# Third mixer: eight attention heads in pairs between dense chunks

**Trace summary.** One profiled execution on the slowest core, in us unless ns is written; L12 is line 12 of the kernel. 1 busy time (PEld: TensorE's weight loads), 2 busy tenths in 40 slices (PEclk: granted clock), 3 DMA queues, 4 the chain that ended last, 5 costly groups with the idle time before them and its releaser, 6 DMA issues.

```text
span 1293.2 us, 22298 instructions
## 1 busy us (share of the span) xinstructions
PE 1232.7 (95%) x8846; PEld 1137.3 (88%) x8846; DVE 525.3 (41%) x948; ACT 671.8 (52%) x920; POOL 959.6 (74%) x750
## 2 busy tenths in 40 slices
PE   4999999999889999999999988999998898999997
PEld 4988999999878999999978658999887776999985
DVE  4755242101673332012625435644204646464402
ACT  5565555433765555434453336566536555565541
POOL 4965879898716789897777326998895855898893
PEclk9999999999999999999989988999998998999999
DMA  6743445545412445455443204464453432455451
GB/s 259 239 170 111 155 160 198 193 164 195 163 66 99 171 160 197 177 180 215 150 172 119 98 33 146 180 225 169 176 213 131 160 134 98 175 216 191 173 191 33
DMA packets 33140, 208.69 MB, mean 161 GB/s; under 512 B 3432, under 2 KB 7656, under 8 KB 8472
## 3 DMA queue, kind: packets, MB, share of 16 engines
q1 hardware_dynamic: 29728, 199.22, 42.9%
q10 hardware_dynamic: 3320, 8.14, 1.9%
HBM read 206.29 MB, written 1.59 MB: 161 GB/s over the span
## 4 chain that ended last, share of the span: by engine, by line
POOL 55%; issue 24%; PE 17%; DVE 2%; ACT 1%; DMA 0%; POOLq 0%; DVEq 0%; SPq 0%; ACTq 0%
POOL w_lo L2343 55%; PE bank L283 5%; PE bank L284 5%; PE bank L285 5%; ACT w_hi L1051 0%; DMA raw<-stream 0%; DVE stats L1669 0%; ACT arena L1516 0%; PE bank L993 0%; ACT h L1149 0%; DVE bank L1683 0%; POOLq L2340 0%; PE bank L1008 0%; DVE arena L2283 0%; DVE stats L1677 0%
## 5 line engine op out<-in xcount | busy, mean ns | idle before, releaser
L2343 POOL TENSOR_TENSOR w_lo<-raw,w_hi 128x512 fp32r<-128x512 f32 x744 | 956.9, 1328 | 313.3 <-ACT w_hi L1051 313.2
L283 PE MATMUL bank<-xs_hi,w_hi 128*128 128x256 f32 x1648 | 475.3, 288 | 24.0 <-POOL w_lo L2343 18.2
L284 PE MATMUL bank<-xs_lo,w_hi 128*128 128x256 f32 x1648 | 471.9, 286 | 0.0
L285 PE MATMUL bank<-xs_hi,w_lo 128*128 128x256 f32 x1648 | 471.5, 286 | 0.0
L1051 ACT ACTIVATE w_hi<-raw 128x2048 fp32r<-128x2048 f32 x186 | 354.7, 1914 | 197.8 <-PE bank L285 161.2
L283 PEld LDWEIGHTS bank<-xs_hi,w_hi 128*128 128x128 f32 x1648 | 322.1, 195 | 30.5 <-issue 29.8
L284 PEld LDWEIGHTS bank<-xs_lo,w_hi 128*128 128x128 f32 x1648 | 322.1, 195 | 0.4 <-issue 0.2
L285 PEld LDWEIGHTS bank<-xs_hi,w_lo 128*128 128x128 f32 x1648 | 322.1, 195 | 0.0
L283 PE MATMUL bank<-hT_hi,w_hi 128*128 128x256 f32 x680 | 195.2, 287 | 1.0 <-issue 0.8
L285 PE MATMUL bank<-hT_hi,w_lo 128*128 128x256 f32 x680 | 192.8, 284 | 0.0
L284 PE MATMUL bank<-hT_lo,w_hi 128*128 128x256 f32 x512 | 144.9, 283 | 0.0
(11 more groups left out here) (321 smaller groups left out, 1403.2 us busy)
## 6 DMA issues: line engine op xcount, KB each, us to landing
raw<-stream SPq DMA_DIRECT2D x186, 1024.0 KB, 4.8
arena<-ln_rows ACTq DMA_DIRECT2D x4, 1024.0 KB, 5.9
arena<-vec_scratch ACTq DMA_DIRECT2D x8, 256.0 KB, 5.8
con<-consts SPq DMA_DIRECT2D x1, 1288.0 KB
h<-x SPq DMA_DIRECT2D x1, 1024.0 KB, 4.9
out<-h SPq DMA_DIRECT2D x4, 256.0 KB, 2.4
con<-pool_mat ACTq DMA_DIRECT2D x1, 768.0 KB, 8.5
vec_scratch<-vec_row ACTq DMA_DIRECT2D x1, 512.0 KB
```

Source lines behind the costliest of these rows:

```text
L283: mm(out, lh, rh, start=start, stop=False, skip_group_check=True)
L284: mm(out, lh, rl, start=False, stop=False, skip_group_check=True)
L285: return mm(out, ll, rh, start=False, stop=stop, skip_group_check=True)
L2343: ins = nc.gpsimd.tensor_tensor(w_lo[:, slot_c].rearrange("p a b -> p (a b)")[:, part], raw[:, slot_r, part], w_hi[:, slot_c].rearrange("p ...
```

**Old kernel.**

| | us |
|---|---|
| median of three runs | 1298.29 |
| the profiled execution | 1294.97 |
| its span | 1293.2 |
| TensorE busy in the span | 1232.7 (95%) |
| ScalarE, VectorE, GpSimd busy | 671.8, 525.3, 959.6 |
| 686 to 771 us (query-key chunks and heads): TensorE, VectorE, ScalarE, GpSimd busy | 80.55, 40.06, 28.97, 33.64; granted clock 0.90 |
| of these 717 to 771 us (the heads) | 49.80, 21.92, 17.69, 10.39; granted clock 0.87 |
| 790 to 920 us (in the feed-forward behind it) | 130.00, 66.24, 78.52, 114.49; granted clock 0.99 |

**Reference program.**

```python
def forgetting_attention(q, k, v, f_pre):
    F = jnp.cumsum(jax.nn.log_sigmoid(f_pre), axis=-1)
    # per block of queries
    logits = q @ k.T * d ** -0.5 + F[:, None] - F[None, :]
    logits = where(kpos <= qpos, logits, -inf)
    return softmax(logits) @ v

def even_mixer(x, w_in, b_in, ml_norm, w_out):
    u = x @ w_in + b_in
    mq, mk, mv, mo, mi, mf, fq, fk, fv, ff = split_sizes(u, ...)
    h_ml = sigmoid(mo) * head_norm(mlstm_chunkwise(mq, mk, mv, mi, mf), ml_norm)
    h_fx = forgetting_attention(fq, fk, fv, ff)
    return concatenate([h_ml, h_fx], -1) @ w_out
x = layer_norm(ALPHA * x + even_mixer(x, ...))
```

**Modification.** The weights of the four fox query-key chunks are laid out anew, so that each holds the queries and keys of one pair of heads. The heads run in pairs as in the first two mixers (`pair_scores`, `pair_turns`, `pair_values`), each between the halves of the next chunk. The final rows of h, the mLSTM result and the output pieces move to other steps; the attention results get a place of their own (`xf_hi`, `xf_lo`); eight banks rotate from step 1 on. `first_heads` (the first mLSTM scores) moves from ahead of the first `ev_mo` chunk to between its halves, and one output gate moves ahead of a square. The three `attention` functions go.

```diff
+        xf_hi, xf_lo = hT_lo[:, 0:4, :], hT_hi[:, 24:28, :]
...
-            def pair_scores(name, p, q, k):
+            def pair_scores(name, p, q, k, gate=None):
...
-                        last[e] = mm(o[e][:, t * T:(t + 1) * T], q(i)[:, t * P:(t + 1) * P], k(i), start=True, stop=True)
+                        last[e] = mm(o[e][:, t * T:(t + 1) * T], q(i)[:, t * P:(t + 1) * P], k(i), start=gate is None or t == 0,
+                                     stop=gate is None, skip_group_check=gate is not None)
+                if gate:
+                    for t in range(TT):
+                        for e in range(2):
+                            row, rows = gate(2 * p + e)
+                            last[e] = mm(o[e][:, t * T:(t + 1) * T], row, rows, start=False, stop=(t == 1), skip_group_check=True)
...
-            dense("ev_mo", 2, after=heads_between)
+            dense("ev_mo", 2, between=lambda i: first_heads() if i == 0 else None, after=heads_between)
...
-            dense("ev_fqk", 4, after=lambda i: variances() if i == 0 else factors() if i == 2 else None)
...
+            def fox_step(p):
+                if p < 4:
+                    evacuated(pe, ("ev_fqk", p))
+                    pair_scores("F", p, lambda i: half(ef, i)[:, 12 + i // 2, :], lambda i: half(ef, i)[:, 16 + i // 2, :],
+                                lambda i: (eye[0:12, 4 + i:5 + i].to_broadcast([12, P]), rowsE[0:12, 1, :]))
+                if p == 1:
+                    factors()
+                if p < 3:
+                    fox_tile(p + 1, 0)
+                elif p == 3:
+                    rows_of_h()
+                else:
+                    half_piece("ev_out", 0, 2, (xm_hi, xm_lo))
+                    half_piece("ev_out", 0, 3, (xm_hi, xm_lo))
+                if p >= 1:
+                    pair_turns("F", p - 1, 32)
+                if p < 3:
+                    fox_tile(p + 1, 1)
+                else:
+                    if p == 3:
+                        pe.wait_ge(S("xs_ready"), XS["ml"])
+                    half_piece("ev_out", 0, 4 * p - 12, (xm_hi, xm_lo))
+                    half_piece("ev_out", 0, 4 * p - 11, (xm_hi, xm_lo))
+                if p == 1:
+                    for t in range(TT):
+                        evacuated(pe, ("ev_fv", 0, t))
+                if p >= 1:
+                    pair_values("F", p - 1, 32, lambda i, s: ve[:, s, 512 + 64 * i:576 + 64 * i])
+            fox_tile(0, 0)
+            fox_tile(0, 1)
+            variances()
+            for p in range(5):
+                if p == 1:
+                    evacuated(pe, "m_rows")
+                    rotating[0] = 8
+                fox_step(p)
+            half_piece("ev_out", 0, 6, (xm_hi, xm_lo))
+            half_piece("ev_out", 0, 7, (xm_hi, xm_lo))
+            last_half("ev_out", 5, (xf_hi, xf_lo), "fx")
...
 # ScalarE
+            for p in range(6):
+                if p >= 2:
+                    pair_high("F", p - 2, xf_hi, 0)
+                if p < 4:
+                    pair_exps("F", p, 32)
...
+                if 1 <= p <= 4:
+                    pair_copies("F", p - 1, 32)
...
 # VectorE
+            for p in range(6):
+                if p >= 2:
+                    pair_low("F", p - 2, (xf_hi, xf_lo), 0)
+                if p < 4:
+                    pair_maxima("F", p, 32, lambda i: (1.0, cc("cmask", 512)))
...
+                if p < 3:
+                    fox_features(p + 1)
+                if p < 4:
+                    pair_probs("F", p, 32)
+                if p == 0:
+                    h_finals(0)
...
-        "ev_mo": by_output(mo), "ev_fqk": by_output(np.concatenate([fq, fk], 1)),
+        "ev_mo": by_output(mo), "ev_fqk": by_output(np.concatenate([x[:, P * n:P * n + P] for n in range(4) for x in (fq, fk)], 1)),
```

More of the change, by code:

```diff
@@ L466, in keep_gate_banks @@
                 gate_free[name] = fills[6:8]
[L468 to L501, removed]
             pe.wait_ge(S("base_loaded"), 32)
@@ L886, in factors, with first_heads @@
                     filled(last, ("mR", n))
[L888 to L895, removed]
+            def first_heads():
+                pe.wait_ge(S("rows_ready"), 1)
+                o = claim(pe, "g_cols")
+                for s in range(TT):
+                    last = nc.tensor.transpose(o[:, 4 * s:4 * s + 4], rowsE[0:4, 1, s * P:(s + 1) * P], eye[0:4, 0:4])
+                filled(last, "g_cols")
+                pe.wait_ge(S("mqk_ready"), 1)
+                scores(0)
+                scores(1)
             def heads_between(i):
@@ L905, in _ @@
             numerators(3)
-            dense("ev_fqk", 4, after=lambda i: variances() if i == 0 else factors() if i == 2 else None)
[L907 to L910, removed]
-                    for t in range(TT):
-                        s = slice(t * P, (t + 1) * P)
-                        last = nc.tensor.transpose(o[:, j * T + t * P:j * T + (t + 1) * P], h[:, 2 * n + j, s], eye)
-                filled(last, ("h_turn", n))
@@ L916, in ml_piece @@
[L916 to L926, removed]
@@ L927, in _, with fox_tile @@
-            last_half("ev_out", 5, (xs_hi[:, 4:8, :], xs_lo[:, 4:8, :]), "fx")
+            def fox_tile(n, j):
+                c = START["ev_fqk"] + n
+                hi, lo = chunk(c)
+                o = claim(pe, ("ev_fqk", n)) if j == 0 else bank[made[("ev_fqk", n)][0]]
+                s = slice(j * P, (j + 1) * P)
+                for k in range(8):
+                    last = three(o[:, j * T:(j + 1) * T], hi[:, k, s], lo[:, k, s], xs_hi[:, k, :], xs_lo[:, k, :],
+                                 start=(k == 0), stop=(k == 7))
+                if j == 1:
+                    used_up(last)
+                    filled_by_chunk(("ev_fqk", n), c)
@@ new lines, in rows_of_h @@
+            def rows_of_h():
+                pe.wait_ge(S("h_final"), 8)
+                for n in range(4):
+                    o = claim(pe, ("h_turn", n))
+                    for j in range(2):
+                        for t in range(TT):
+                            s = slice(t * P, (t + 1) * P)
+                            last = nc.tensor.transpose(o[:, j * T + t * P:j * T + (t + 1) * P], h[:, 2 * n + j, s], eye)
+                    filled(last, ("h_turn", n))
+            def fox_step(p):
[22 more added lines that the diff above has]
+                if p == 1:
+                    for t in range(TT):
+                        evacuated(pe, ("ev_fv", 0, t))
+                if p >= 1:
+                    pair_values("F", p - 1, 32, lambda i, s: ve[:, s, 512 + 64 * i:576 + 64 * i])
@@ L1175, in norm @@
                 high(3)
[L1177 to L1204, removed]
             def mlp(name, opened=False):
@@ L1447, in _ @@
             cut(START["ev_mo"] + 1 + AHEAD)
+            output_gate(0)
             square_head(0)
             weights_of(2)
-            output_gate(0)
             cut(START["ev_fv"] + AHEAD)
@@ L1462, in _ @@
             af(rowsE[0:4, 5, :], rowsE[0:4, 5, :], ACT.Sqrt).then_inc(S("m_root"), 1)
[L1463 to L1468, removed]
-            warm(ACT.Exp)
[L1471 to L1486, removed]
+            warm(ACT.Exp)
+            for p in range(6):
[3 more added lines that the diff above has]
+                    pair_exps("F", p, 32)
+                if p == 1:
+                    for n in range(2):
+                        act.wait_ge(S("ml_final"), n + 1)
+                        o = bank[made[("mR", n)][0]]
+                        af(xm_hi[:, 2 * n:2 * n + 2, :].rearrange("p a b -> p (a b)"), o[:, :], ACT.Copy)\
+                            .then_inc(S("xs_hi"), 1)
+                if 1 <= p <= 4:
+                    pair_copies("F", p - 1, 32)
+                if p == 3:
+                    for n in range(4):
+                        o = full(act, ("h_turn", n))
+                        drained(af(pair_of_h(n), o[:, :], ACT.Copy), ("h_turn", n))
+                if p < 2:
+                    cut(START["ev_fqk"] + 2 + p + AHEAD)
+                elif p == 2:
+                    cut(START["ev_out"] + AHEAD)
+                elif p == 4:
+                    cut(START["ev_out"] + 1 + AHEAD)
             chunks_and_root("ev_out", 4, 2)
@@ L1744, in rows_applied @@
                 dve.wait_ge(S("ln_applied"), 2 * (i - 5) + t + 1)
[L1746 to L1750, removed]
-                        nm = small[:, 2 * (b % 2):2 * (b % 2) + 2]
-                        more = bias(i)
-                        if more:
-                            link(v.scalar_tensor_tensor(o[:, :], o[:, :], more[0], more[1], ALU.mult, ALU.add))
-                        if i >= 2:
-                            evacuated(dve, (name, "S", i - 2))
-                        v.tensor_reduce(nm, o[:, :].rearrange("p (t k) -> p t k", t=TT), AX.X, ALU.max, negate=True)\
-                            .then_inc(S("negmax"), 1)
-                    if 1 <= i <= heads:
-                        a = i - 1
-                        b = base + a
```

(96 more changed lines are left out.)

**Forecast.** TensorE was taken to bound the heads' stretch and the following feed-forward. Savings of 16 us together, less 4 us of added feature waits, net 12 to 13 us, gave 1285.5 us, range 1280 to 1291.

**After the run.** Run time went down by 1.1%.

The changed kernel took 1282.36 us (median of five, 1279.72 to 1291.7) where the kernel before took 1298.29: the medians are 15.9 us apart. The ratio over all runs, 0.989 with a 95% interval of 0.9862 to 0.9919, gives 14 us or 1.1%, because one of the five is about 10 us longer than the others. That one is the profiled execution. It has a wait of 4.0 us near 50 us and a low clock around it (first two fences), in code that the change doesn't touch. The trace of the kernel before has no such wait; why some runs have it stays open.

What follows compares the result with a forecast made beforehand.

Steps and rivals of the forecast that it cites:

- TensorE bounds the stretch, weights don't: Third mixer's heads, 686 to 771 us: TensorE busy 80.55 of 85 us; GpSimd, preparing weights, busy only 34 us.
- Query-key in pairs saves 5.5 us: Fox heads' query-key matmuls: two heads take 2.5 us, a first-mixer pair 1.13 us; four pairs save 5.5 us.
- The gates share rows and keep their 10 us: Fox heads' gate matmuls: all use the same 12 rows of the array, so their 10 us stay.
- Values save 5.5 us: Fox heads' value matmuls: 9.8 us in all fall to 4.3 us at the first mixer's 1.08 us a pair.
- The waits for the low part of the attention output (4.2 us) go, because of eight banks and distance: Output projection: waits of 2.43 and 1.75 us should go, as eight banks rotate and pieces stand further from their inputs.
- The chain from the scores to the values doesn't show: Fox heads: maxima, exponentials and normalisation have 10 us or more of dense work and transposes ahead, so no wait shows.
- Moving the first mLSTM scores behind half a chunk gains 1 us: Ahead of the first mLSTM scores: the 1.81 us wait moves behind half a dense chunk; 1 us of it counted.
- Waiting for the features costs 4 us: Each fox pair waits for the just-ended chunk's features, about 1.8 us, partly hidden: 4 us added in all.
- Dense work is only moved, and covers the chain: Heads' stretch: dense work and rows of h only move; 10 us or more of dense work and transposes precede the chain.

**Why the prediction was right in the sum and wrong in some of its terms.**

**The main cause.** TensorE bounds the heads' stretch of the third mixer (from the first fox query-key chunk to the last half of the output projection), and the change makes its small float32 matmuls cheaper by the company they stand in. It took 13.6 us out of that stretch (85.27 to 71.65). The kernel went from 1298.29 to 1282.36 us in the medians, 15.9 us; its ratio of 0.989 (0.9862 to 0.9919) gives 14 us. The number that shows the cause: with the whole change kept, but each gate matmul put back directly behind its query-key matmul, head by head, the kernel took 1295.59 us, ratio to the kernel before 0.9996 (0.9966 to 1.0025), and the stretch 83.86 us. That undoes both what running two heads at once and what grouping by shape brought to the scores; the sum below tells them apart. By starts of the rows, a float32 matmul of 256 columns at full clock takes

- 0.62 us where query-key (64 rows) and gate (12 rows) alternate, before and in that run: 5.0 us a pair;
- 0.48 us in a series of its own kind, as the gates now have it: four in 1.92 us;
- 0.27 us where four query-key matmuls of two heads lie in the two halves of the rows: four in 1.06 us. With both heads on the same rows they took 1.92 us.

A pair's scores went from 5.0 to 2.98 us, 8.0 us for four pairs: 3.4 from running two at once (4 x 0.86), 4.6 from no longer alternating two shapes (4 x 1.15, 1.15 being 4.99 less eight times 0.48). The values add 3.9 us: a head's two matmuls took 1.0 us, now two heads' four take 1.02, and with full-size matmuls put between the two heads each took 1.0 again (8.6 us in all instead of 4.3; the stretch 76.01 us). Together 11.9 of the 13.6 us; the rest is 0.9 us less waiting (4.45 to 3.58) and 0.8 us that is put down to the clock, not shown apart.

The Trainium skill, "TensorEngine Tiling (Array Packing)", section Key Properties, says that different tiles can run at the same time and that a change of tiling mode drains the array. The trace agrees with both: 1.06 against 1.92 us, and 0.62 against 0.48 us. It shows the price of the change of shape, not the draining itself.

**Point by point.**

- *TensorE bounds the stretch, weights don't.* Right: no wait for the weights there, and 12.75 of the 13.6 us saved are its busy time.
- *Query-key in pairs saves 5.5 us.* Right: by the starts of the rows 10.0 to 4.2 us, 5.7 (by busy time 11.2 to 4.5, 6.7).
- *The gates share rows and keep their 10 us.* Wrong: by starts 10.0 to 7.7 us, by busy time 11.3 to 9.4, and 8.3 to 8.8 in runs with less low clock on them. That they can't run at once was right (0.48 us each, in series), but grouped they no longer pay for the change of shape. The forecast took this as zero; it is 2.3 us.
- *Values save 5.5 us.* Right by busy time, 9.8 to 4.3 us. Of these 3.9 us are the overlap; the rest is that some of the earlier ones ran at the low clock (1.72 and 1.97 us a head instead of 1.08).
- *The waits for the low part of the attention output (4.2 us) go, because of eight banks and distance.* They went. The part of the banks wasn't tried alone.
- *The chain from the scores to the values doesn't show.* It showed once, as a 0.90 us wait for ScalarE's copies; another 0.23 us, for the low part of the mLSTM result, wasn't counted either.
- *Moving the first mLSTM scores behind half a chunk gains 1 us.* Wrong in sign: it costs 1.0 us (36.79 us with the scores and ScalarE's order put back, 37.80 with the move, both at full clock). The 1.81 us wait went, but the rotation now gives the third head's scores the bank of the first output-gate chunk, and they wait 2.81 us for the sigmoid behind a 1.28 us table load. The prediction looked at the scores' own chain and not at who held the bank.
- *Waiting for the features costs 4 us.* Less: 1.75 and 0.69 us, 2.4.
- *Dense work is only moved, and covers the chain.* The cover wasn't needed, and the move costs waits: with the pairs behind all four chunks the stretch took 67.77 us and the kernel 1275.67 us (ratio 0.9848, 0.9812 to 0.9884). The chain hides as well behind the next pair's 3.0 us of scores and two pieces of the output projection (0.9 us of waits in the stretch instead of 3.6). So 2.7 us of waits, most of them the ones for the features that the forecast priced, could have been saved. The rest of the 3.9 us between the two stretches is clock: an execution of the interleaved kernel at the same clock of 0.90, with only a pair's value matmuls in another order, had 70.19 us.

That the sum came out is in part luck, because the misses cancel. Its terms give 12.2 us (5.5 + 5.5 + 4.2 + 1 - 4). The stretches of the two traces gained 12.5 us (13.6 in the heads' stretch less 1.1 ahead of it). Better than forecast were the gates (2.3 us), the waits for the features (1.6), query-key (0.2) and a small wait that went too (0.3); worse were the first mLSTM scores (2.1), the value matmuls at full clock (1.6) and the waits not counted (1.1); some 0.8 us is put down to the clock. The medians are 15.9 us apart, 3 us more than forecast (1285.5 against 1282.36). The profiled execution of the kernel with only the value matmuls reordered, 1280.44 us in the median, shows 15.1 us less in the heads' stretch, so this rest may lie there, at the clock; that wasn't settled.

**The order of issue.** The forecast took its price from the first mixer, whose pairs alternate the two heads' matmuls. The alternation isn't needed: issued head by head, four query-key matmuls took 1.14 us and four value matmuls 1.09, as with alternation (1.13 and 1.08). What counts is that the heads lie in different rows or columns and stand next to each other, with nothing of another shape between.

**What to carry to other kernels.**

Group small float32 matmuls by shape, and put those that use different halves of the array side by side; a 12-row matmul behind every 64-row one cost 0.14 us on each of the two. Before moving dense work between heads to hide a chain, check whether the pair's own work hides it already: work that needs the result of a chunk that has just ended buys a new wait. And when an instruction group moves in a kernel whose PSUM banks rotate, look at who gets whose bank afterwards.

**What the runs showed of the hardware that wasn't expected.**

- Four float32 matmuls, two in each half of the rows (or columns), take 1.06 us whether they come as A B A B or A A B B. In the order A A B B two records start together at once, in the first 0.3 us of the row (first fence, at 704.68 us). With all four on the same rows only one has started by then (second fence, at 694.46 us), so the two can't be those of one matmul, or of two on the same rows. B's first matmul therefore began beside A's first, ahead of A's second:

```profile
L588 PE MATMUL bank<-arena x2: 480/480/480, 704.7 to 704.7; 64*128 64x256 f32 x2
```

```profile
L588 PE MATMUL bank<-arena x1: 479/479/479, 694.5 to 694.5; 64*128 64x256 f32 x1
```

  The Trainium skill, "TensorE: Matmul & The Clock Gate", Part 3, The mechanism, says that matmuls start and end strictly in program order. The starts above differ from that for A A B B, and the measurement decides.
- Rearranged matmuls change the clock as well as their own time. The heads' stretch had a mean granted clock of 0.88 in the changed kernel, 0.90 with the pairs behind the chunks, 0.85 with both heads on the same rows and 0.84 with the gates alternating, so that 8.0 us of slower order became 12.2 us. But it was 0.90 with a pair's value matmuls only reordered and 0.91 with them apart, so small differences in it say little. In the changed kernel the lower of the two levels came in or right behind the scores and gates of three of the four pairs (from about 708.3, 718.6 and 738.9 us; a dense matmul then takes 0.41 us instead of 0.28), and not behind those of the fourth. What sets it off wasn't separated.
